# Routed experts: a seventh weight buffer, another order inside a pair of experts, and filler work ahead of the first pair

**Profile.** One profiled execution on the slowest core, in us unless ns is written; L12 is line 12 of the kernel. 1 busy time (PEld: TensorE's weight loads), 2 busy tenths in 40 slices (PEclk: granted clock), 3 DMA queues, 4 the chain that ended last, 5 costly groups with the idle time before them and its releaser, 6 DMA issues.

```text
span 1602.6 us, 20553 instructions
## 1 busy us (share of the span) xinstructions
PE 1528.4 (95%) x8296; PEld 1039.3 (65%) x8296; DVE 919.1 (57%) x1426; ACT 646.0 (40%) x1028; POOL 38.6 (2%) x67
## 2 busy tenths in 40 slices
PE   8999999997999989999989999999999999999998
PEld 7775333333887743333357775798897777678997
DVE  4887111114898741211179864687787974667555
ACT  5352111102644421111056764544456766444443
POOL 0100000000000000000030000000002000000000
PEclk9998999999999999999999999999999999999999
DMA  9967999999664589999964444568764454447541
GB/s 313 326 233 288 385 429 427 428 428 292 209 174 172 213 366 428 429 426 429 414 195 168 158 165 175 191 237 310 277 255 170 141 209 158 184 158 273 200 158 27
DMA packets 115563, 425.26 MB, mean 265 GB/s; under 512 B 5052, under 2 KB 7576, under 8 KB 102536
## 3 DMA queue, kind: packets, MB, share of 16 engines
q1 hardware_dynamic: 111808, 416.76, 68.4%
q0 software_dynamic: 2304, 6.95, 1.4%
q10 hardware_dynamic: 1352, 0.18, 0.1%
HBM read 421.78 MB, written 1.05 MB: 264 GB/s over the span
## 4 chain that ended last, share of the span: by engine, by line
PE 67%; DMA 12%; DVE 10%; ACT 5%; DVEq 3%; issue 1%; SPq 0%; ACTq 0%
PE bank L629 40%; DMA ring<-in_moe_w 11%; PE bank L1494 10%; PE bank L1512 4%; DVE ring_r L3030 2%; PE bank L2776 2%; PE bank L1467 1%; PE bank L1524 1%; DMA ring<-in_w_ff 1%; PE bank L2778 1%; ACT in_whi L2860 1%; PE bank L2679 1%; PE bank L2699 1%; DVE y_sb L3173 1%; DMA ring<-in_gla_w_in 1%
## 5 line engine op out<-in xcount | busy, mean ns | idle before, releaser
L1494 PE MATMUL bank<-ring,arena 128*64 128x512 f32 x1024 | 225.0, 594 | 3.9 <-DMA ring<-in_moe_w 3.8
L629 PE MATMUL bank<-ring_r,x_hi 128*128 128x512 f32 x528 | 207.1, 392 | 0.0
L580 DVE TENSOR_TENSOR parts_dit<-ring,parts_dit 128x2048 fp32r<-128x2048 f32 x66 | 151.3, 2292 | 74.7 <-ACT parts_dit L577 74.7
L1494 PEld LDWEIGHTS bank<-ring,arena 128*64 128x64 f32 x1024 | 75.5, 137 | 150.1 <-issue 149.9
L577 ACT CAST parts_dit<-ring 128x2048 fp32r<-128x2048 f32 x66 | 125.1, 1898 | 95.4 <-PE bank L629 82.7
L629 PE MATMUL bank<-x_hi,parts_dit 128*128 128x256 f32 x896 | 160.6, 281 | 0.0
L629 PE MATMUL bank<-parts_dit,f_hi 128*128 128x512 f32 x512 | 160.3, 394 | 0.3 <-DVE parts_dit L580 0.3
L1803 DVE TENSOR_TENSOR arena<-arena,bank 128x512 f32<-128x512 f32 x16 | 17.2, 1075 | 211.4 <-PE bank L1494 211.4
L629 PEld LDWEIGHTS bank<-x_hi,parts_dit 128*128 128x128 f32 x896 | 137.8, 188 | 0.5
L1512 PE MATMUL bank<-arena 128*64 128x512 f32 x512 | 115.1, 602 | 20.9 <-ACT arena L1632 19.3
L629 PE MATMUL bank<-x_lo,parts_dit 128*128 128x256 f32 x448 | 125.3, 280 | 0.0
(11 more groups left out here) (380 smaller groups left out, 2600.3 us busy)
## 6 DMA issues: line engine op xcount, KB each, us to landing
ring<-in_moe_w SPq DMA_DIRECT2D x64, 2048.0 KB, 17.0
ring<-in_w_ff SPq DMA_DIRECT2D x32, 2048.0 KB, 9.0
arena<-in_moe_w SPq DMA_DIRECT2D x28, 2048.0 KB, 15.7
ring<-in_w_ada SPq DMA_DIRECT2D x24, 2048.0 KB, 9.0
ring<-in_w_in SPq DMA_DIRECT2D x20, 2048.0 KB, 9.0
ring<-in_mlstm_w_in SPq DMA_DIRECT2D x8, 2048.0 KB, 15.5
ring<-in_gla_w_in SPq DMA_DIRECT2D x5, 2048.0 KB, 12.8
arena<-in_moe_w SPq DMA_DIRECT2D x8, 1024.0 KB, 17.1
```

The costliest lines, as they stand in the source:

```text
L580: return nc.vector.tensor_tensor(part_view(where, 1, h, form), half_of(ring[:, SLOT_OF[n], :], form, h), part_view(where, 0, h, form).bitc ...
L629: last = pe.matmul(out, a[ka], b[kb], start=(first and i == 0), stop=(final and i == 2))
L1494: last = pe.matmul(bank[halves[h], :], s_x[p // 2 % 2][:, c, at:at + CAP], w[h][:, c, :], start=(c == 0), stop=(c == DC - 1))
```

**Timings so far.**

| | us |
|---|---|
| median of 3 runs (lowest, highest) | 1606.6 (1601.7, 1607.1) |
| the profiled execution, its own time | 1604.4 |
| its span, first to last instruction | 1602.6 |
| mean granted clock of TensorE, share of full | 0.992 |
| PE busy; DVE; ACT; POOL | 1528.4; 919.1; 646.0; 38.6 |

**Computes.**

```python
def grouped_moe(x, w_router, w1, w3, w2):
    ...
    aff = jax.nn.sigmoid((t @ w_router).astype(jnp.float32))
    ...                      # best group of 4 experts, then its best two; gates sum to 1
    y = jnp.zeros((T, D), jnp.float32)
    for e in range(N_EXPERTS):
        h = jax.nn.silu(t @ w1[e]) * (t @ w3[e])
        y = y + gates[:, e:e + 1] * (h @ w2[e])
    return y.reshape(B, S, D)
```

**Modification.**

- **Last pair.** Its two w3 come in halves too. PE first turns the gates, then does the first half of the w3 matmuls, then the scatter of pair 6, then the second half.
- **In a pair.** ACT copies the hidden values before the gates and picked tokens (pairs 0 to 6).
- **`slots`.** One comparison over all experts asked for, in place of one instruction for each expert and half of the tokens. Places count from 1, and tokens not chosen have place 0; the gates are multiplied in by an instruction of their own.
- **Head.** ACT turns the first 128 tokens before it works out the norm of the second 128. Filler: 1 instead of 3 before the first routing and 2 + l behind it; 3 instead of 4 - l while the choice is worked out; 1 + l instead of l before the picking (l is the layer).
- Two semaphores of the mLSTM are shared with those of the other mixer.

```diff
-        ARENA = 18464
+        ARENA = 21536
...
+        more_slots = area(36, (ROLES + 1 - SLOTS) * SLOT, (ROLES + 1 - SLOTS, SLOT))
+        def place_of(k, p):
+            return SECOND if k == 0 and p % 2 else k
...
+        def last_use(k, l, p):
+            return NP * l + (p - 1 if k == 0 else p)
...
-                    if p:
-                        sp.wait_ge(e_free[k], NP * l + p)
+                    if p == 1 and k == 0:
+                        sp.wait_ge(in_used, QUARTERS * (STREAM[("gla_out", "ml_out")[l], N_OUT - 1] + 1))
+                    elif p:
+                        sp.wait_ge(e_free[k], last_use(k, l, p))
...
-                    if p == NP - 1 and k >= SLOTS:
-                        to, src = to[:, 0:2, :], src[:, 0:2, :]
-                    sp.dma_start(to, src).then_inc(e_landed[k], 16)
+                    if p == NP - 1 and k >= 2:
+                        c = src.shape[1] // 2
+                        to, src = to[:, 0:c, :], src[:, 0:c, :]
+                    sp.dma_start(to, src).then_inc(e_landed[place_of(k, p)], 16)
+                    if p == NP - 1 and k == 3:
+                        for j in (2, 3):
+                            w = A["moe_w3"][l, NE - 2 + j % 2].rearrange("(p c) n -> p c n", p=P)
+                            sp.dma_start(e_slot(j, FE)[:, DC // 2:DC, :], w[:, DC // 2:DC, :]).then_inc(e_up_rest, 16)
...
                 if tt == 0:
-                    keep_clock(pe, ps[1], 3)
+                    keep_clock(pe, ps[1], 1)
                 route_pe(pe, l, tt)
+                if tt == 0:
+                    keep_clock(pe, ps[1], 2 + l)
...
-            keep_clock(pe, ps[2], 4 - l)
+            keep_clock(pe, ps[2], 3)
...
-            keep_clock(pe, ps[2], l)
+            keep_clock(pe, ps[2], 1 + l)
...
             def next_tokens(p):
                 pe.wait_ge(p_pick[l], p + 2)
+                if p:
+                    pe.wait_ge(p_x[l], kept_after(p - 1))
...
-                up_pair(p, 2, ps[5])
-                next_tokens(p)
-                if p == NP - 1:
-                    next_back(p)
+                if p < NP - 1:
+                    up_pair(p, 2, ps[5])
+                    next_tokens(p)
+                else:
+                    next_tokens(p)
+                    up_pair(p, 2, ps[5], lambda: next_back(p))
...
                 nc.scalar.activation(s_act, ps[4][:, :], ACT.Silu).then_inc(p_act[l], 1)
+                if p < NP - 1:
+                    keep_hidden(p)
...
-            for i in range(n):
-                e = e0 + i
-                for tt in range(TT):
-                    last = nc.vector.tensor_scalar(to[:, tt, i * CAP:(i + 1) * CAP], k("slots"), place[:, tt, e:e + 1],
-                                                   weight[:, tt, e:e + 1], ALU.is_equal, ALU.mult)
+            return nc.vector.tensor_tensor(to.rearrange("p t (e s) -> p t e s", e=n),
+                                           k("slots").unsqueeze(1).unsqueeze(1).broadcast_to([P, TT, n, CAP]),
+                                           place[:, :, e0:e0 + n].unsqueeze(3).broadcast_to([P, TT, n, CAP]), ALU.is_equal)
...
-    nc = bacc.Bacc("TRN2", target_bir_lowering=False, num_devices=1)
+    nc = bacc.Bacc("TRN2", target_bir_lowering=False, num_devices=1, dynamic_dma_scratch_size=4096)
```

More of the change, by code:

```diff
@@ L318, in build @@
         NP, ROLES = NE // 2, 6
+        SECOND = ROLES
         def by_rows(w, n0, n):
@@ L1369, in build, with up @@
         s_gateT = area(18, 2 * T, (2, T))
[L1370 to L1377, removed]
+        s_y = area(28, D)
+        s_act = area(20, FE)
+        s_mul = area(22, FE)
+        s_hid = area(32, 4 * P, (4, P))
+        def up(pe, k, bank0, first_bank=None, at=None):
+            w = e_slot(k if at is None else at, FE)
             for b in range(2):
@@ L1438, in four @@
                     count = i * (MOE_BODY // 2) + (NP * l + j // 2 + 1)
-                    e_arrived(pe, half, count)
-                    up(pe, half, 0)
+                    at = place_of(half, j // 2)
+                    e_arrived(pe, at, count if half else i + arrivals(0, l, j // 2))
+                    up(pe, half, 0, at=at)
                     e_arrived(pe, 2 + half, count)
+                    if i is LAST_FOUR and j == MOE_BODY - 2:
+                        e_up_rest_arrived(pe, l)
                     up(pe, 2 + half, 2, m_gate[l])
@@ L1480, in gathered_tensor, with up_pair @@
         def gathered_tensor(pe, l):
-            def up_pair(p, k0, bank):
-                w = [e_slot(k0 + h, FE) for h in range(2)]
+            def up_pair(p, k0, bank, between=None):
+                w = [e_slot(place_of(k0 + h, p), FE) for h in range(2)]
                 for h in range(2):
-                    e_arrived(pe, k0 + h, NP * l + p + 1)
+                    e_arrived(pe, place_of(k0 + h, p), arrivals(k0 + h, l, p))
                 for c in range(DC):
+                    if between is not None and c == DC // 2:
+                        between()
+                        e_up_rest_arrived(pe, l)
                     if k0 == 0 and p == 0 and c % 2 == 0:
@@ L1614, in keep_outputs, with keep_hidden @@
                 last.then_inc(p_out[l], 1)
+            def keep_hidden(p):
+                act.wait_ge(p_turn[l], p + 1)
+                nc.scalar.copy(s_hid, view(ps[4][:, :], "p (f s) -> p f s", f=4)).then_inc(p_hid[l], 1)
             for p in range(NP):
@@ L1630, in gathered_scalar @@
                     last.then_inc(p_x[l], 1)
-                act.wait_ge(p_turn[l], p + 1)
-                nc.scalar.copy(s_hid, view(ps[4][:, :], "p (f s) -> p f s", f=4)).then_inc(p_hid[l], 1)
+                if p == NP - 1:
+                    keep_hidden(p)
             act.wait_ge(p_back[l], NP - 1)
```

60 lines of the change are left out of this document (39 added, 21 removed).

**After the run.** Run time went down by 0.57%.

The changed kernel takes 1597.24 us (median of 6 runs, 1595.56 to 1599.55), against 1606.86 for the kernel before in the same runs (6 runs, 1601.73 to 1608.19): a ratio of 0.9943, 95% interval 0.9932 to 0.9953. The forecast was 1595.5 with a range of 1588 to 1602. Run again later beside other kernels, the same file gave 0.9963 (0.9951 to 0.9976), 1600.66 us. So by the two ratios the change gives 6 to 9 us: right in sign, inside the range, near the forecast. The experiments show that the sum was not put together as I had said.

What follows compares the result with a forecast made beforehand. The prediction took the expert weight stream's DMA bandwidth (29.4 us a pair) as the bound. Layer 0: 4.0 + 1.2 = 5.2; layer 1: 3.3 - 0.8 + 1.2 = 3.7; 8.9 us off 1604.4 gives 1595.5 us, range 1588 to 1602.

Steps and rivals of the forecast that it cites:

- Seventh buffer, 4.0 + 2.5 us: Expert weight stream: one more buffer regains idle time, 4.0 us in layer 0, 3.3 less 0.8 in layer 1.
- standstill: Weight stream idle with all six buffers full: 4.0 us lost at 160 to 166, 3.3 at 582 to 588.
- rival 2: Expert weight stream: the standstill only moves, since pair 0 frees buffer 4 at its end; 1598.0 us, chance 0.17.
- The new wait at buffer 4: SP stands until pair 0's down matmuls free buffer 4: 0.8 us lost in layer 1, nothing in layer 0.
- Last pair, 1.2 us a layer: Pair 6's to pair 7's down matmuls: PE's row of work 31.0 us instead of 32.3, counted as 1.2 gained.
- ACT's order hidden: Pairs 0 to 5: PE gains 0.82 us a pair, to 28.0, hidden because the stream needs 29.4.
- Slots hidden: New comparison in `slots`: up to 2.3 us longer is hidden in layer 0, and any gain is hidden too.
- Head, nothing: Head before the experts: filler and ACT's order off the path, clock at the w_ada matmuls as before, 0 us.
- rival 1: Layer 0's head: the filler holds the clock, so the stream starts 2.4 us earlier; 1593.1 us, chance 0.2.
- rival 4: POOL's queue: smaller descriptor store makes each small load wait for the one before, 84 us of issues; 1645 us, chance 0.05.
- the sign that I had named: Sign that the forecast is wrong: a gap in POOL's issues at 38 to 47 us.
- the sum of 8.9 us: Whole kernel: 5.2 us gained in layer 0 and 3.7 in layer 1, taken from 1604.4 to 1595.5 us.

Runs made afterwards that it cites:

- both together: Kernel before plus the seventh weight buffer and ACT's new order in the pair; head, slots and last pair as before: 1604.87 us, ratio 0.9989.
- other load order: Changed kernel, pair 0's arena buffers loaded ahead of the waiting ring buffer, pair 2's first up matrix ahead of pair 1's second-stage matrices: 1598.20 us, ratio 0.9944.

**Why the prediction was right, and which steps were not.**

- **Seventh buffer, 4.0 + 2.5 us: the step that failed.** "The stream gains the idle time." Three pairs of kernels with and without it put it at 0.8 to 1.4 us in stage 0 and 1.2 to 2.0 in stage 1, some 2.5 to 3.2 us in place of 6.5. Two reasons are shown. PE's chain, with the old order, ends little over a microsecond before the stream's and takes over (the seventh buffer alone). And with a PE chain that is short enough, half of the standstill moves on to the next buffers that pair 0 frees (both together). The second is my rival 2, which I had held off with "the head brings that moment forward"; but I looked at buffer 4 alone and took both w3 as "free to go". By my own rows pair 0's w3 matmuls end at 155.7 + 14.0 = 169.7 and full rate comes 1.55 us later, at 171.2, when the stream was covered only until 144.1 + 1.6 + 5 x 4.9 = 170.2. In the changed kernel, whose head 0 is shorter, only the dents at buffer 4 are left. Besides, in layer 0 the head works on the same standstill: with the new head and six buffers 1.3 us of it were left, so the two gains cannot be added.
- **The new wait at buffer 4** came as forecast in layer 1 (0.8 us at 597 to 602), and in layer 0 too (0.75 us at 176 to 180), where I had counted none.
- **Last pair, 1.2 us a layer:** the mechanism is right, the size 0.82. My row of PE work was 31.0 us and is 31.49: the halves of w3 and the scatter each take 3.6 us from start to start, where I had 3.5, and the turn of the gates takes 0.37 instead of 0.25. The halves landed in time.
- **ACT's order hidden:** right in the kernel before (1.0007). With the seventh buffer and the old order PE's chain is the bound; the new order then gives 1.0 us over both stages (437.1 to 436.1), and in the changed kernel none that the runs can tell.
- **Slots hidden:** in the stages not refuted; one instruction of 0.69 us stands in the place of eight (1.87 us), worth some 0.9 us of head 0, under what the runs can tell in the time. In the old head it did more, by the clock (next point).
- **Head, nothing: wrong, in two ways.** At the w_ada product the clock held in one profile of the changed kernel and not in the other, and with the old filler it did both too (3 of 8 profiles with the new counts, 4 of 6 with the old); so what rival 1 says happened in the first profile, but the filler did not decide it. That the fall can differ between runs is what I had quoted the Trainium skill for (TensorE: Matmul & The Clock Gate, Part 1); the two profiles of one kernel now show it, 1.92 and 3.64 us. Besides, I had looked at one fall only. In the kernel before, PE waits 1.65 us for the first comparison of slots in layer 0 and then picks tokens at a low clock (0.58 from 150 to 154 us). In the kernel with ACT's order alone, whose head is the old one, it waits 1.97 us, and then:

```profile
149.92 0.39 PE L1467 MATMUL bank<-s_pick,x_hi 128*128 128x256 f32 x1 [1.97 <-DVE s_pick L1655]
```

```profile
149.00:153.00 4.00, 3.08 (x16) 3.08 (x17) 3.70 (x12) 0.59 (x1) 0.00 (x0) 0.68 1.00 430
153.00:157.00 4.00, 4.00 (x26) 2.91 (x26) 3.35 (x13) 1.76 (x3) 0.00 (x0) 0.89 1.00 426
```

  All four profiles with the old head and the old slots have that second fall in layer 0, and none of the ten with the new slots or the new filler has it. With the clock held at the w_ada product head 0 goes from 23.85 to 21.13 us, 2.7 us, and pair 0 frees its buffers as much earlier. With the old filler and the new slots it is 21.16, so the new slots are enough. This is a gain that I had not counted. The new head is no safeguard in layer 1: two profiles with it (ACT as before, other load order) have a fall just ahead of the picking, and a head 1 of 23.6 us in place of 21.9.
- **POOL's queue** (rival 4): the sign that I had named came, a gap in POOL's issues. The last of the small loads waits 8.25 us, and the gain row goes out at 54.02 instead of 45.85:

```profile
44.25 0.75 POOL L3360 DMA_DIRECT2D gains<-in_q_norm_b  x1
53.25 0.78 POOL L3360 DMA_DIRECT2D gains<-in_k_norm_b  x1 [8.25 <-issue]
54.02 0.57 POOL L3364 DMA_DIRECT2D rows<-in_gla_norm_g  x1
```

  All 12 profiles with the store of 4 KB have this gap, of 8.3 to 12.3 us, and the two with the larger store (before, ACT's order alone) have none. So the gap goes with the smaller store, but it comes once and not at every load. The row lands 4.8 us after its issue and is first read at 81.6: my 84 us of issues and 1645 us did not come. Whether the row loads, which now move later, cost the mixer of layer 0 something is open: PE's wait for DVE there (L1296 in the changed kernel) is nothing in one profile with the gap, 1.1 to 2.9 us in the others with it, and 0 and 1.1 in the two without.

So the sum of 8.9 us came near by errors that offset each other, and that is luck. Three of the profiles in which the w_ada product of layer 0 ran at full clock (ACT's order alone, the same with the seventh buffer, the changed kernel) let the parts be read from the sums of heads and stages. The seventh buffer gives 3.2 us (485.13 to 481.92) where I had 6.5. From there to the changed kernel it is another 3.2 (481.92 to 478.75): the last pair 1.6 of it, where I had 2.4, and the rest of the change, head and slots, 1.5, where I had nothing. Together that is 6.4 us, between the two measured values, and each part is read from single profiles. The profile of the kernel before lies 2.1 us above that of ACT's order alone (487.26 and 485.13), and its w_ada product ran at half clock.

Why the first measurement has some 3 us more than the second is not settled. Falls of the clock, 1.3 to 1.8 us each in the profiles, are of that size, and so is the difference of 3.1 us ahead of head 0, but no run counted either in the timed executions.

**What to carry to other kernels.**

A stream that stands still is worth what it loses only if nothing else ends close behind it: work out both chains to their ends, since no more can be gained than what lies between the two ends. One more buffer covers a standstill only until the next buffer that the same late work frees; so write down for every transfer behind it when its buffer comes free, and ask whether the late work can start sooner. And look at the granted clock over the whole head, window by window, before a stretch of it is costed at nothing.

**What was not expected of the hardware.**

The granted clock of one kernel, at one and the same instruction, was 1.00 in one profile and 0.50 in the next (w_ada product, 1.92 and 3.64 us), and the same happened to a row of matmuls in the middle of the steady stage behind a wait of 0.82 us (7.09 and 8.78 us). A head that runs at full clock in one profile need not do so in the next.

With POOL's store for descriptors cut to 4 KB, the last of its small loads was issued 8.3 to 12.3 us late in 12 of 12 profiles, and in none of the two with the larger store.
